# Weights stored tile by tile and sample states token by token

### Which function is being tuned?

```python
x = x + 0.5 * rms_norm(swiglu(rms_norm(x, g[0]), ffn1_w_in, ffn1_w_out), g[1])   # D -> 2*2816 -> D
m, nba, nbb, hl = mixer(rms_norm(x, g[2]), buf_a, buf_b, h0, p, l)
x = x + rms_norm(m, g[3])
x = x + rms_norm(cross_attn(rms_norm(x, g[4]), mem_k, mem_v, w_q, w_o), g[5])
x = x + 0.5 * rms_norm(swiglu(rms_norm(x, g[7]), ffn2_w_in, ffn2_w_out), g[8])

def mixer(u, buf_a, buf_b, h0, p, l):
    a_in, b_x, b_g, g_a, g_b = split(u @ w_in + b_in)        # D -> 6*D
    a_glu = a_in[..., :D_A] * sigmoid(a_in[..., D_A:])
    a_conv, new_buf_a = causal_dw_conv(a_glu, buf_a)         # width 31, keeps the last 30 rows
    y_a = silu(layer_norm(a_conv)) @ w_a_out
    b_conv, new_buf_b = causal_dw_conv(b_x, buf_b)           # width 4, keeps the last 3 rows
    h, h_last = rg_lru(b_conv, h0)
    y_b = (h * gelu(b_g)) @ w_b_out
    merged = sigmoid(g_a) * y_a + sigmoid(g_b) * y_b
    return merged @ w_out, new_buf_a, new_buf_b, h_last
```

### What was edited?

The host lays out each weight so that one tile's share of a partition is one run: 2,048 elements for the 256-column tiles and 2,816 for the down-projection's, where before a run was one row of a tile, 256 or 128 elements. The sample states are laid out per group and token by token with the 8 sequences innermost, in memory and in `AGS`, `BXS`, `AGF` and `BXF`, so the columns of the sample tile are transposed when VectorE writes them and when ScalarE reads the convolution's sums. One DMA loads each state where there were eight. The copy of the 22 old rows was one DMA for each layer, issued on SyncE at the head of its program for group 0's mixer of that layer (for layer 0 no wait stands ahead of it); now it is one for each mixer stage, issued when the new rows are ready.

```diff
-    sca = dram_in("sca", [DEPTH, 128, NCH, NSEQ_S, 30])
-    scb = dram_in("scb", [DEPTH, 128, NCH, NSEQ_S, 3])
-    slh = dram_in("slh", [DEPTH, 128, NCH, NSEQ_S])
+    sca = dram_in("sca", [DEPTH, NGRP, 128, NCH, 30 * SQG])
+    scb = dram_in("scb", [DEPTH, NGRP, 128, NCH, 3 * SQG])
+    slh = dram_in("slh", [DEPTH, NGRP, 128, NCH * SQG])
     consts_d = dram_in("consts", [128, NCH, NROW])
-    w_in = dram_in("w_in", [DEPTH, D, DIN])
-    w_a_out = dram_in("w_a_out", [DEPTH, D, D])
-    w_b_out = dram_in("w_b_out", [DEPTH, D, D])
-    w_out = dram_in("w_out", [DEPTH, D, D])
+    w_in = dram_in("w_in", [DEPTH, DIN // 256, 128, SLOT_ELEMS])
...
+    ffn1_w_out = dram_in("ffn1_w_out", [DEPTH, NCH, 128, DOWN_ELEMS])
...
-    ca_s = dram_out("ca_s", [DEPTH, 128, NCH, NSEQ_S, 30])
-    cb_s = dram_out("cb_s", [DEPTH, 128, NCH, NSEQ_S, 3])
-    lh_s = dram_out("lh_s", [DEPTH, 128, NCH, NSEQ_S])
+    ca_s = dram_out("ca_s", [DEPTH, NGRP, 128, NCH, 30 * SQG])
+    cb_s = dram_out("cb_s", [DEPTH, NGRP, 128, NCH, 3 * SQG])
+    lh_s = dram_out("lh_s", [DEPTH, NGRP, 128, NCH * SQG])
...
-    def ags(c):
-        return AGS[:, c * SQG * 38:(c + 1) * SQG * 38].rearrange("p (s t) -> p s t", t=38)
-
-    def bxs(c):
-        return BXS[:, c * SQG * 11:(c + 1) * SQG * 11].rearrange("p (s t) -> p s t", t=11)
+    def ags(c, t0, n=DS):
+
+        return AGS[:, (c * 38 + t0) * SQG:(c * 38 + t0 + n) * SQG]
+
+    def bxs(c, t0, n=DS):
+        return BXS[:, (c * 11 + t0) * SQG:(c * 11 + t0 + n) * SQG]
+
+    def by_seq(ap):
+
+        return ap.rearrange("p (t s) -> p s t", s=SQG)
...
-                        rhs = Bc(BXR + c % 4, 27 + c0 + k, n) if t < LAST else bxs(c)[:, :, k:k + DS]
+                        rhs = Bc(BXR + c % 4, 27 + c0 + k, n) if t < LAST else bxs(c, k)
...
-                        rhs = Bc(AGL + c, c0 + k, n) if t < LAST else ags(c)[:, :, k:k + DS]
+                        rhs = Bc(AGL + c, c0 + k, n) if t < LAST else ags(c, k)
...
-                    e.activation(out=Yr(g, SL_X(c), t), in_=psum[bank_of["cb", st, c, t]][:, 0:n], func=AF.Identity,
+                    ps = psum[bank_of["cb", st, c, t]][:, 0:n]
+                    e.activation(out=Yr(g, SL_X(c), t) if t < LAST else v3(Yr(g, SL_X(c), t)),
+                                 in_=ps if t < LAST else by_seq(ps), func=AF.Identity,
...
-                e.scalar_tensor_tensor(out=ags(m)[:, :, 30:38], in0=v3(p1[:, 0:n]), scalar=b1, in1=v3(sg), op0=ALU.add,
+                e.scalar_tensor_tensor(out=by_seq(ags(m, 30)), in0=v3(p1[:, 0:n]), scalar=b1, in1=v3(sg), op0=ALU.add,
                                        op1=ALU.mult).then_inc(*dv.up(("ags", st, m)))
-                e.scalar_tensor_tensor(out=AGF[:, m * (SG + 30):m * (SG + 30) + SG], in0=p1[:, 0:n], scalar=b1, in1=sg,
+                e.scalar_tensor_tensor(out=by_seq(AGF[:, m * (SG + 30):m * (SG + 30) + SG]), in0=v3(p1[:, 0:n]), scalar=b1, in1=v3(sg),
                                        op0=ALU.add, op1=ALU.mult).then_inc(*dv.up(("ag", st, m, t)))
...
-                dst = RING[:, s * SLOT_ELEMS:(s + 1) * SLOT_ELEMS].rearrange("p (k m) -> p k m", m=256)
-                e.dma_start(out=dst, in_=wap[st[1]][:, c0:c0 + 256].rearrange("(k p) m -> p k m", p=128)).then_inc(
+                e.dma_start(out=RING[:, s * SLOT_ELEMS:(s + 1) * SLOT_ELEMS], in_=wap[st[1], c0 // 256]).then_inc(
...
-                dst = OUTW[:, (m % 3) * DOWN_ELEMS:(m % 3 + 1) * DOWN_ELEMS].rearrange("p (k m) -> p k m", m=128)
-                e.dma_start(out=dst, in_=FFN_W[st[2]][1][st[1]][:, m * 128:(m + 1) * 128].rearrange(
-                    "(k p) m -> p k m", p=128)).then_inc(*ow_sem[m % 3].up(("ow", st, m), by=16))
+                e.dma_start(out=OUTW[:, (m % 3) * DOWN_ELEMS:(m % 3 + 1) * DOWN_ELEMS], in_=FFN_W[st[2]][1][st[1], m]).then_inc(
+                    *ow_sem[m % 3].up(("ow", st, m), by=16))
...
-                e.dma_start(out=ags(c)[:, :, 0:30], in_=sca[l][:, c, s0:s0 + SQG, :]).then_inc(*sa_in.up(("sa", st), by=16))
-            for c in range(NCH):
-                e.dma_start(out=bxs(c)[:, :, 0:3], in_=scb[l][:, c, s0:s0 + SQG, :]).then_inc(*sb_in.up(("sb", st), by=16))
+            e.dma_start(out=AGS.rearrange("p (c x) -> p c x", c=NCH)[:, :, 0:30 * SQG], in_=sca[l, g]).then_inc(
+                *sa_in.up(("sa", st), by=16))
+            e.dma_start(out=BXS[:, :].rearrange("p (c x) -> p c x", c=NCH)[:, :, 0:3 * SQG], in_=scb[l, g]).then_inc(
+                *sb_in.up(("sb", st), by=16))
...
-            e.dma_start(out=H0B[:, :].rearrange("p (c s) -> p c s", s=SQG), in_=slh[l][:, :, s0:s0 + SQG]).then_inc(
+            e.dma_start(out=H0B[:, :], in_=slh[l, g]).then_inc(
                 *sh_in.up(("sh", st), by=16))
-            if g == 0:
-                e.dma_start(out=ca_s[l][:, :, :, 0:22], in_=sca[l][:, :, :, 8:30]).then_inc(*cp_out.up(("cp", l), by=16))
             agf3 = AGF[:, :].rearrange("p (c x) -> p c x", x=SG + 30)
             bxf3 = BXF[:, :].rearrange("p (c x) -> p c x", x=SG + 3)
             w.wait_ge(*dv.at(("bx", st, 7, 2)))
-            for c in range(NCH):
-                e.dma_start(out=cb_s[l][:, c, s0:s0 + SQG, :], in_=v3(bxf3[:, c, 0:SG])[:, :, 5:8]).then_inc(
-                    *cb_out.up(("cbs", st), by=16))
+            e.dma_start(out=cb_s[l, g], in_=bxf3[:, :, 5 * SQG:8 * SQG]).then_inc(*cb_out.up(("cbs", st), by=16))
             if g == NGRP - 1:
                 e.dma_start(out=cb_p[l], in_=bxf3[:, :, SG:SG + 3]).then_inc(*cb_out.up(("cbp", l), ("cbs", st), by=16))
             w.wait_ge(*dv.at(("ag", st, 7, 2)))
-            for c in range(NCH):
-                e.dma_start(out=ca_s[l][:, c, s0:s0 + SQG, 22:30], in_=v3(agf3[:, c, 0:SG])).then_inc(*ca_out.up(("cas", st), by=16))
+            e.dma_start(out=ca_s[l, g][:, :, 0:22 * SQG], in_=sca[l, g][:, :, 8 * SQG:30 * SQG]).then_inc(
+                *cp_out.up(("cp", st), by=16))
+            e.dma_start(out=ca_s[l, g][:, :, 22 * SQG:30 * SQG], in_=agf3[:, :, 0:SG]).then_inc(*ca_out.up(("cas", st), by=16))
             if g == NGRP - 1:
                 e.dma_start(out=ca_p[l], in_=agf3[:, :, SG:SG + 30]).then_inc(*ca_out.up(("cap", l), ("cas", st), by=16))
-            hl3 = HLB[:, :].rearrange("p (c x) -> p c x", x=8)
             w.wait_ge(*dv.at(("hlb", st, 7)))
-            e.dma_start(out=lh_s[l][:, :, s0:s0 + SQG], in_=hl3[:, :, 0:SQG]).then_inc(*lh_out.up(("lhs", st), by=16))
+            e.dma_start(out=lh_s[l, g], in_=HLB[:, :]).then_inc(*lh_out.up(("lhs", st), by=16))
...
+def _tiles(a, cols):
+
+    t = a.reshape(DEPTH, a.shape[1] // 128, 128, a.shape[2] // cols, cols).transpose(0, 3, 2, 1, 4)
+    return np.ascontiguousarray(t.reshape(DEPTH, a.shape[2] // cols, 128, -1))
...
+        a6 = sa[:, sl_].reshape(DEPTH, NGRP, SQG, 30, NCH, 128)
+        m["sca"] = np.ascontiguousarray(a6.transpose(0, 1, 5, 4, 3, 2)).reshape(DEPTH, NGRP, 128, NCH, 30 * SQG)
```

More of the change, by code:

```diff
@@ L139, in build_once @@
     vc = dram_in("vc", [DEPTH, NSEQ_S, 128, 2, D])
-    sca = dram_in("sca", [DEPTH, 128, NCH, NSEQ_S, 30])
-    scb = dram_in("scb", [DEPTH, 128, NCH, NSEQ_S, 3])
-    slh = dram_in("slh", [DEPTH, 128, NCH, NSEQ_S])
+    sca = dram_in("sca", [DEPTH, NGRP, 128, NCH, 30 * SQG])
+    scb = dram_in("scb", [DEPTH, NGRP, 128, NCH, 3 * SQG])
+    slh = dram_in("slh", [DEPTH, NGRP, 128, NCH * SQG])
     consts_d = dram_in("consts", [128, NCH, NROW])
-    w_in = dram_in("w_in", [DEPTH, D, DIN])
-    w_a_out = dram_in("w_a_out", [DEPTH, D, D])
-    w_b_out = dram_in("w_b_out", [DEPTH, D, D])
-    w_out = dram_in("w_out", [DEPTH, D, D])
+    w_in = dram_in("w_in", [DEPTH, DIN // 256, 128, SLOT_ELEMS])
+    w_a_out = dram_in("w_a_out", [DEPTH, D // 256, 128, SLOT_ELEMS])
+    w_b_out = dram_in("w_b_out", [DEPTH, D // 256, 128, SLOT_ELEMS])
+    w_out = dram_in("w_out", [DEPTH, D // 256, 128, SLOT_ELEMS])
     lru_w_a = dram_in("lru_w_a", [DEPTH, 8, 128, 128])
     lru_w_x = dram_in("lru_w_x", [DEPTH, 8, 128, 128])
[L150 to L157, removed]
+    xa_w_q = dram_in("xa_w_q", [DEPTH, D // 256, 128, SLOT_ELEMS])
+    xa_w_k = dram_in("xa_w_k", [DEPTH, D // 256, 128, SLOT_ELEMS])
+    xa_w_v = dram_in("xa_w_v", [DEPTH, D // 256, 128, SLOT_ELEMS])
+    xa_w_o = dram_in("xa_w_o", [DEPTH, D // 256, 128, SLOT_ELEMS])
+    ffn1_w_in = dram_in("ffn1_w_in", [DEPTH, 2 * DFF // 256, 128, SLOT_ELEMS])
+    ffn1_w_out = dram_in("ffn1_w_out", [DEPTH, NCH, 128, DOWN_ELEMS])
+    ffn2_w_in = dram_in("ffn2_w_in", [DEPTH, 2 * DFF // 256, 128, SLOT_ELEMS])
+    ffn2_w_out = dram_in("ffn2_w_out", [DEPTH, NCH, 128, DOWN_ELEMS])
     yout = dram_out("yout", [128, NCH, TOKC])
@@ L1088, in mixer @@
                     w.wait_ge(*dv.at(("hg", st, 7)))
-                    e.activation(out=Yr(g, c, t), in_=psum[bank_of["ca", st, c, t]][:, 0:n], func=AF.Identity,
+                    ps = psum[bank_of["ca", st, c, t]][:, 0:n]
```

(38 more changed lines are left out.)

### Where does the old version spend its time?

How to read it: one execution, slowest core, us unless ns; L and a number is a source line. 1 busy time by engine, 2 the same in 40 slices (tenths; PEclk the granted TensorE clock), 3 DMA queues, 4 the chain that set the end, 5 groups by cost and what they waited for, 6 DMA issues and landing times.

```text
span 5190.2 us, 76314 instructions; the slowest of 8 cores (5136.2 to 5190.2 us)
## 1 busy us (share of the span) xinstructions
PE 4511.7 (87%) x27904; PEld 2195.2 (42%) x27904; DVE 1861.0 (36%) x3852; ACT 1867.0 (36%) x3817; POOL 520.0 (10%) x590
## 2 busy tenths in 40 slices
PE   3999898589899899859989989986998988997698
PEld 1444344334444344434434444443444444444344
DVE  1126345231323544424131463542304165353322
ACT  2136244341314614424131461452323264344312
POOL 0110011011011001100101100100111110000110
PEclk8999999589999999959989999986999999997799
DMA  9776646856566545544666676445565669343653
GB/s 94 68 51 54 16 62 80 70 73 75 56 72 45 50 16 66 94 76 57 71 115 75 47 46 29 66 57 77 66 69 60 76 42 36 39 59 49 93 70 63
DMA packets 791480, 321.74 MB, mean 62 GB/s; under 512 B 379856, under 2 KB 773072, under 8 KB 790608
## 3 DMA queue, kind: packets, MB, share of 16 engines
q0 software_dynamic: 664704, 285.32, 52.5%
q1 hardware_dynamic: 126416, 31.55, 7.3%
HBM read 587.15 MB, written 17.84 MB: 117 GB/s over the span
## 4 chain that ended last, share of the span: by engine, by line
PE 68%; DVE 12%; DMA 7%; ACT 6%; issue 5%; DVEq 0%; ACTq 0%; POOL 0%; POOLq 0%; SPq 0%
PE ps L453 13%; PE ps L508 12%; PE ps L511 12%; PE ps L541 10%; PE ps L662 8%; PE ps L555 3%; DVE TMPD L1226 3%; PE ps L707 2%; DVE S L1228 2%; DMA RING<-ffn_w_in 2%; DVE X L1228 2%; ACT B L1152 1%; DMA RING<-w_in 1%; PE ps L775 1%; DMA X<-vc 1%
## 5 line engine op out<-in xcount | busy, mean ns | idle before, releaser
L453 PE MATMUL ps<-B,OUTW 128*128 128x512 bf16 (+1 forms) x5760 | 947.7, 319 | 20.2 <-ACT RSTD L853 8.3
L508 PE MATMUL ps<-U,RING 128*128 128x512 bf16 (+1 forms) x4224 | 767.0, 322 | 75.7 <-DVE U L1214 33.0
L541 PE MATMUL ps<-U,RING 128*128 128x512 bf16 (+1 forms) x4608 | 760.5, 322 | 66.5 <-issue 21.6
L511 PE MATMUL ps<-U,RING 128*128 128x512 bf16 (+1 forms) x4224 | 750.1, 321 | 0.0
L1339 DVE TENSOR_TENSOR B<-TMPA,ps 128x512 bf16<-128x512 f32 (+1 forms) x528 | 270.2, 532 | 1040.7 <-PE ps L511 953.6
L453 PEld LDWEIGHTS ps<-B,OUTW 128*128 128x128 bf16 x5760 | 434.8, 98 | 481.8 <-issue 42.5
L981 ACT ACTIVATE TMPA<-ps 128x512 f32<-128x512 f32 (+1 forms) x528 | 249.3, 472 | 1014.0 <-PE ps L508 1005.8
L541 PEld LDWEIGHTS ps<-U,RING 128*128 128x128 bf16 x4608 | 355.1, 99 | 453.7 <-issue 106.0
L508 PEld LDWEIGHTS ps<-U,RING 128*128 128x128 bf16 x4224 | 329.8, 98 | 438.9 <-issue 121.9
L662 PE MATMUL ps<-B,OUTW 128*128 128x512 bf16 x1984 | 474.9, 385 | 32.5 <-DVE OUTW L1449 32.5
L511 PEld LDWEIGHTS ps<-U,RING 128*128 128x128 bf16 x4224 | 332.2, 99 | 341.9 <-issue 20.0
(11 more groups left out here) (213 smaller groups left out, 4768.6 us busy)
## 6 DMA issues: line engine op xcount, KB each, us to landing
RING<-ffn_w_in POOLq DMA_DIRECT2D x176, 512.0 KB, 8.3
RING<-w_in POOLq DMA_DIRECT2D x96, 512.0 KB, 7.8
OUTW<-ffn_w_out POOLq DMA_DIRECT2D x64, 704.0 KB, 8.3
RING<-w_b_out POOLq DMA_DIRECT2D x16, 512.0 KB, 8.7
OUTW<-w_out POOLq DMA_DIRECT2D x16, 512.0 KB, 9.9
RING<-w_a_out POOLq DMA_DIRECT2D x16, 512.0 KB, 5.7
RING<-xa_w_k POOLq DMA_DIRECT2D x16, 512.0 KB, 11.8
RING<-xa_w_v POOLq DMA_DIRECT2D x16, 512.0 KB, 7.6
```

The costliest lines, as they stand in the source:

```text
L453: ins = e.matmul(py[:, 0:n], lhsT=W[:, k, :], rhs=rhs_of(k, t), start=k == 0, stop=k == kk - 1)
L508: ins = e.matmul(pg[:, 0:n], lhsT=Wg[:, k, a:a + 128], rhs=Ur(k, t), start=k == 0, stop=k == NCH - 1)
L511: ins = e.matmul(pu[:, 0:n], lhsT=Wu[:, k, a:a + 128], rhs=Ur(k, t), start=k == 0, stop=k == NCH - 1)
L541: ins = e.matmul(ps[:, 0:n], lhsT=W[:, k, (m % 2) * 128:(m % 2 + 1) * 128], rhs=Ur(k, t), start=k == 0, stop=k == NCH - 1)
```

### How fast was the old version?

| what | value |
|---|---|
| time before, median of 3 runs | 5210.14 us (5209.9 to 5255.62) |
| the profiled execution's own time | 5191.77 us |
| its span, slowest core (5) | 5190.2 us |
| spans of the other cores | 5136.2 to 5178.3 us |
| granted TensorE clock, cores | 0.922 to 0.927 of 2.4 GHz |
| TensorE matmul busy | 4511.7 us (87%) |
| VectorE, ScalarE, GpSimd busy | 1861.0, 1867.0, 520.0 us |
| DMA packets, bytes | 791480, 321.74 MB |
| of these under 512 B | 379856 |
| 0 to 65 us: DMA engines busy, moved | 0.99, 133 GB/s |
| 65 to 130 us: DMA engines busy, moved, clock | 0.86, 55 GB/s, 0.73 |
| state loads `sca`, `scb`, per mixer | 8 x 60 KB, 8 x 6 KB |

### What was expected?

The prediction took TensorE, busy for 87% of the span, to bound the kernel. Its terms summed to -80 us, with 10 us more gained for lower-clock stretches, giving 5120 us, range 5055 to 5180.

### Did it help?

Faster: a run takes 1.6% less time than it did.

The change makes the kernel faster: 5116.92 us (median of 5 runs, 5109.85 to 5401.53) against 5210.14 us (5 runs, 5187.25 to 5289.27). In some executions of any kernel the cores of one die are granted a lower clock and take some per cent longer, and every ratio here leaves these out. The ratio is 0.9836, with a 95% interval from 0.98 to 0.9871. The profiled execution took 5116.92 us, and the spans of its cores go from 5086.5 to 5115.4 us. The slowest core's span fell by 74.8 us (5190.2 to 5115.4), the mean of the eight by 57.6 us (5157.3 to 5099.7).

The account below looks back on a forecast made before the run.

Parts of the forecast that it names:

- the first and largest step: At the kernel's start, short DMA pieces of the state copy and weight tiles make TensorE wait; forecast -57 us.
- Start of the kernel: First 130 us: moving the early copy and lengthening weight runs shortens two waits for weight tiles, -43 and -14 us.
- the first wait: At the very start, 41.19 us for the first weight tile; expected to shrink by a third, -14 us.
- the second wait: At 101 us, 48.54 us more for a weight tile; expected to go almost wholly, -43 us.
- Mixer waits: Later waits, mainly input-projection weight tiles queued behind 16 state loads, plus up-projection and the down-projection tile: -18 us.
- Long convolution: In the long convolution's matmuls, contiguous sample columns may give back a third of the excess over 2.4 GHz pace: -5 us.
- Lower clock: Stretches of lower clock that follow the waits at the start: 10 us more gained.

### Why was the prediction right, and where it was not?

The prediction said 5120 us, and 5116.92 us was measured. The direction is right, and so is the first and largest step in kind: weight tiles came late at the start because of short DMA pieces. That the number is so close is in part luck, of two sorts. Several terms missed in ways that offset each other, and the 93 us that were measured rest on a session in which the kernel before took longer than elsewhere. Those of its executions that enter a ratio took 5167.1 and 5173.7 us in the mean of two later sessions. Against the 5113.2 us of the changed kernel in the first session, or its one comparable execution of 5106.23 us in the last, the gain would be some 54 to 68 us, where 90 were forecast.

**The main cause.** The gain comes from short DMA pieces of the sample states that are gone: the copy of old rows in 88-byte runs and the stores of new rows in 12- and 32-byte runs. With the state layout alone changed, weights and the copy's place as before, the time was 0.9906 of the kernel before in the same session, and the mean span of the cores 5098.1 us against 5135.7. The whole change has 5098.3. In the traces TensorE's idle time fell from 623.9 to 573.9 us with the layout alone, and to the same 573.9 with everything.

**Start of the kernel, forecast -57 us.** The prediction took 43 us from the wait for a weight tile at 101 us and 14 us from the first wait. The end of the first up-projection came 45.1 us earlier (267.1 to 222.0, mean of the cores). TensorE's first matmul started 10.1 us earlier, where 14 were forecast. Its later waits for weight tiles in this stage went from 33.5 us to nothing, where 43 were forecast. So the term of the second wait was mis-sized, by a reading: the 48.54 us from 101.22 us on are the time of a transfer in the chain, and TensorE worked for part of it. Its timeline before, core 5, 125 to 152 us:

```profile
131.08 3.57 PE L508 MATMUL ps<-U,RING 128*128 128x512 bf16 x8 [30.35 <-DMA RING<-ffn_w_in]
...
150.11 1.89 PE L508 MATMUL ps<-U,RING 128*128 128x512 bf16 x8 [1.83 <-DMA RING<-ffn_w_in]
```

More than 32.2 us could not be won there. The prediction left open how the gain splits between the copy and the weight runs. With only the copy moved the first up-projection ended 40.7 us earlier and 0.7 us of the later waits were left; with only the weights tiled it ended 18.6 us earlier and 25.0 us were left. With the copy at its old place but in 704-byte pieces 1.9 us were left. So a 123.4 us transfer in 88-byte pieces made most of the second wait. The first wait was shortened most by the weight runs: TensorE started at 44.4 us before, at 33.8 with only the weights tiled, at 39.3 with only the copy moved and at 44.1 with only the states relaid.

**Mixer waits, forecast -18 us.** The cause was wrong, and the size fits only by luck. The prediction took the 18.9 us of waits for input-projection weights on the slowest core and blamed state loads queued ahead of them. On that core the waits that went were 40.5 us, more than half of them waits with no releaser ("issue"), which the prediction did not count; in the mean of the cores they were 16.9 us (13.3 "issue", 3.6 for weight tiles). When seven eighths of the short stores were left out and the loads kept as they were, they fell below 1 us on every core. The stores travel on another queue than the weights but on the same 16 engines. That they hold up the fetch of TensorE's instructions is the reading that fits the packets of the instruction queue best.

**Long convolution, forecast -5 us.** This term was mis-sized, with little weight in the sum. On core 4, whose long convolutions have no stop in either trace, the four stages took 120.7, 120.3, 120.8 and 120.6 us before and 119.4, 119.0, 121.1 and 121.1 us after, 1.8 us less in all.

**A missing term, about +10 us.** The prediction gave the weight layout no cost. The stretch with the switch to the second group grew from 1150.2 to 1160.2 us; with the weights tiled alone it took 1158.7 us, with the states relaid alone 1148.6 us. The chain of work there, core 0, 2400 to 2640 us, first with only the states relaid, then with the whole change:

```profile
2562.57 16.33 DMA S<-xin
```

```profile
2554.28 24.68 DMA S<-xin
```

TensorE's waits for the squares of the new activations, core 0, 2480 to 2680 us, in the same order of kernels (total us, times, longest):

```profile
PE ps L431 <- ACT SQ L849: 9.0, 2, 8.5
```

```profile
PE ps L431 <- ACT SQ L849: 23.4, 1, 23.4
```

And the DMA issues of the three weight tiles that are issued right behind the first of these activation tiles, core 0, 2550 to 2554 us and 2554.9 to 2557 us:

```profile
OUTW<-ffn_w_out POOLq DMA_DIRECT2D x3, 704.0 KB, 39.2
```

```profile
OUTW<-ffn_w_out POOLq DMA_DIRECT2D x3, 704.0 KB, 17.6
```

The weight tiles, which nobody needs yet, land in a median of 17.6 us instead of 39.2. The two large activation tiles, which ScalarE and then TensorE wait for, land in a median of 24.9 us instead of 13.1. The Trainium skill (DMA: Bandwidth & Descriptors, Queues, rings and completion order) says that each DMA engine takes turns between its queues packet by packet. The direction agrees, if the pieces that the profile counts stand for such turns: the mean piece of the weights' queue grew from 429 bytes (285.32 MB in 664,704) to 3,157 (285.31 MB in 90,368). That the turns are the reason was not tested apart. Counted together, the weight tiles and the later copy gained 11.1 us at the start (233.1 to 222.0) and gave 11.6 back at the switch (1148.6 to 1160.2): beside the state layout their net share is nil.

**Lower clock, forecast -10 us.** This term was mis-sized. The granted clock from 65 to 130 us did rise, from 0.73 to 0.92 of 2.4 GHz on the slowest cores. But TensorE did little work there before: outside its waits it needed 180.1 us to the end of the first up-projection before and 178.8 us after, 1.3 us less. Over the whole span its idle time fell by 50.0 us in the mean and the mean span by 57.6 us, which leaves at most 7.6 us for all else.

**Why the time moved more than the mean core.** The time is that of the slowest core. Before, the waits on "issue" in the input projection and the long convolution and on `w_in` tiles fell unevenly: 40.5 us on core 5, 35.0 on core 0 and 19.3 on core 3, and these were the three longest spans (5190.2, 5178.3 and 5169.8 us). Core 2, with 18.4 us and a span of 5143.4, does not fit as well; on core 6 they were 0.8 us, and its span was the shortest (5136.2). After, no core has any, and the spans lie within 28.9 us instead of 54.0. A run bears this out: with most short stores left out, the mean core gained 10.0 us on the same kernel in the same session (5138.3 to 5128.3), the slowest 33.1 us (5173.7 to 5140.6).

So of the 57.6 us between the mean cores of the two traces, 45.1 are the start, 16.9 are the waits that the short stores caused, 10.0 were given back at the switch of groups, and the rest, 5.6, is spread over stretches that no run separates. This sum holds for these two executions. The one of the kernel before is some 20 us longer than that kernel is elsewhere, and which terms hold them stays open.

### What carries over to other kernels?

Count a transfer by its pieces, not by its bytes: 1.4 MB in 88-byte runs took over 120 us to land, in 704-byte runs 26.8 us, and weight tiles of another queue came late for as long. When TensorE stands with no releaser named, look at what the DMA engines carry just then, since its instructions come over them. Before lengthening the runs of a prefetch that nobody waits for, ask which urgent transfer of another queue will have to share with it: here weight tiles that came some 20 us sooner cost 10 us. And the length of a transfer in the chain is not yet a wait: take the idle time of the engine before the instruction that it released.

### What did the runs show of the hardware?

A stream of short pieces goes with stops of TensorE for which no semaphore is outstanding. In the kernel before there was one of 10.04 us in the input projection; with the copy moved behind the new rows there was one of 4.62 us inside a run of convolution taps, just behind an instruction packet that had been in flight for 3.4 us. With seven eighths of the short stores left out no stop of over 1 us was left. Moving such a stream to a place where TensorE waits for no data did not hide it: with the copy moved and the weights tiled, such stops came to 33.8 us where they were 14.0, and the ratio was 0.9989 in spite of the gain at the start.

Longer pieces on one queue slow the transfers of another: with only the weights tiled, the table of constants landed in 28.3 us instead of 15.6 and the 2 MB tiles of activations at the start in 35.2 us instead of 20.2 (core 0 of both).

Sample columns that lie in one run are read by the matmul no faster than eight runs of eight columns: 1.8 us of 482 us.
